# S5 taps and outputs placed inside projection blocks, weight remainder placed inside the S5 chain

**Profile.** One profiled execution on the slowest core, in us unless ns is written; L12 is line 12 of the kernel. 1 busy time (PEld: TensorE's weight loads), 2 busy tenths in 40 slices (PEclk: granted clock), 3 DMA queues, 4 the chain that ended last, 5 costly groups with the idle time before them and its releaser, 6 DMA issues.

```text
span 1420.0 us, 29230 instructions
## 1 busy us (share of the span) xinstructions
PE 1368.9 (96%) x10652; PEld 1245.6 (88%) x10652; DVE 947.2 (67%) x1593; ACT 590.4 (42%) x1455; POOL 568.5 (40%) x645
## 2 busy tenths in 40 slices
PE   6999899989989999999999999999999999999996
PEld 4899899988978888888799999999999997887675
DVE  5517786775366666788879666666665657686397
ACT  6524344345556656625544332333333326443120
POOL 3888857781033434233331443432443434000041
PEclk8999999999999999999999999999999999999998
DMA  9431444334364545432133454454444448996894
GB/s 328 138 102 47 109 106 134 104 88 151 98 217 130 164 135 165 140 122 75 67 105 114 138 164 155 151 186 168 135 138 159 147 167 328 365 374 234 281 319 163
DMA packets 184409, 234.64 MB, mean 165 GB/s; under 512 B 17708, under 2 KB 118640, under 8 KB 184304
## 3 DMA queue, kind: packets, MB, share of 16 engines
q1 hardware_dynamic: 181424, 221.52, 48.1%
q10 hardware_dynamic: 2880, 11.72, 2.1%
HBM read 170.29 MB, written 61.73 MB: 163 GB/s over the span
## 4 chain that ended last, share of the span: by engine, by line
PE 61%; DVE 5%; ACT 4%; issue 3%; DMA 2%; POOL 2%; SPq 0%; POOLq 0%; ACTq 0%; DVEq 0%
PE bank L2345 28%; PE bank L2259 13%; PE bank L305 3%; PE bank L1678 2%; PE bank L1132 2%; PE bank L1141 2%; PE bank L1638 2%; PE bank L2276 1%; PE bank L1143 1%; ACT hp L1728 1%; PE bank L1174 1%; PE bank L1165 1%; ACT vp L1279 1%; PE bank L1092 1%; PE bank L1099 1%
## 5 line engine op out<-in xcount | busy, mean ns | idle before, releaser
L2259 PE MATMUL bank<-split 128*128 128x512 f32 x924 | 213.9, 392 | 4.5 <-DVE split L2392 2.5
L2259 PEld LDWEIGHTS bank<-split 128*128 128x128 f32 x924 | 173.8, 189 | 46.7 <-DVE split L2388 6.7
L2345 PE MATMUL bank<-Tlo,rh 128*128 128x272 f32 x640 | 184.7, 289 | 0.0
L2345 PE MATMUL bank<-Thi,rh 128*128 128x272 f32 x640 | 184.2, 288 | 0.0
L2345 PE MATMUL bank<-Thi,rl 128*128 128x272 f32 x640 | 184.0, 288 | 0.0
L305 PE MATMUL bank<-hT_hi,whi 128*128 128x384 f32 (+1 forms) x504 | 166.7, 331 | 1.9 <-DVE wlo L295 1.7
L305 PE MATMUL bank<-hT_hi,wlo 128*128 128x384 f32 (+1 forms) x504 | 164.9, 327 | 0.0
L305 PE MATMUL bank<-hT_lo,whi 128*128 128x384 f32 (+1 forms) x504 | 164.7, 327 | 0.0
L2345 PE MATMUL bank<-hT_lo,rh 128*128 128x272 f32 x480 | 138.5, 289 | 0.0
L2345 PE MATMUL bank<-hT_hi,rl 128*128 128x272 f32 x480 | 138.4, 288 | 0.0
L2345 PE MATMUL bank<-hT_hi,rh 128*128 128x272 f32 x480 | 137.9, 287 | 0.0
(11 more groups left out here) (450 smaller groups left out, 3358.7 us busy)
## 6 DMA issues: line engine op xcount, KB each, us to landing
wada<-w_ada SPq DMA_DIRECT2D x12, 2048.0 KB, 8.9
raw<-w_up SPq DMA_DIRECT2D x40, 512.0 KB, 5.0
wsum<-w_down SPq DMA_DIRECT2D x11, 1024.0 KB, 5.6
wt<-wsum SPq DMA_DIRECT2D x11, 1024.0 KB, 4.0
rW<-wt SPq DMA_DIRECT2D x44, 256.0 KB, 6.6
split<-split SPq DMA_DIRECT2D x22, 512.0 KB, 5.4
wraw<-w_in SPq DMA_DIRECT2D x21, 512.0 KB, 4.3
rows<-convrow ACTq DMA_DIRECT2D x16, 577.5 KB, 3.6
```

Of the source, the lines that this page charges most:

```text
L2259: last = pe.matmul(ps[down_bank(q, r)][:], a[:, rows], w, start=(k == 0 and m == 0), stop=(k == KH - 1 and m == 2))
L2345: last = pe.matmul(ps[banks[c]][:, 0:NC], w[:, ks], a, start=(n < 3 and k == 0 and p == 0), stop=(k == 3 and p == 2), skip_group_check=True)
```

**Starting point.**

| what | value |
|---|---|
| time, median of 3 (lowest to highest) | 1422.05 us (1420.64 to 1422.45) |
| profiled execution, its own time / its span | 1421.72 us / 1420.0 us |
| TensorE busy | 1368.9 us, 96% of the span |
| VectorE / ScalarE / GpSimd busy | 947.2 / 590.4 / 568.5 us |
| mean granted TensorE clock | 0.986 of full speed |
| 145 to 159 us: TensorE busy, granted clock | 7.83 of 14 us, 0.76 |
| 207 to 216 us: TensorE busy, granted clock | 8.50 of 9 us, 1.00 |
| 264 to 275 us: TensorE busy, granted clock | 9.56 of 11 us, 1.00 |

**Reference program.**

```python
h = layer_norm(x) * (1 + sc1) + sh1                        # 1024 + 64 rows, 1024 wide
u, q, k, v, z, b_raw, a_raw = split(h @ w_in)              # the input projection
# S5 on u, 512 wide: 32 groups x 16 channels, each group one 64-dim complex state
bu = einsum('blgj,gpj->blgp', u, b)                        # into the states
hs = associative_scan(combine, (A, f * bu), axis=1)        # along positions
y  = Re(einsum('blgp,gjp->blgj', hs, c)) + d_skip * u      # outputs
y  = gelu(y); za, zb = split(y @ w_glu); y_a = za * sigmoid(zb)
# q, k, v: causal conv (width 4) + SiLU, then gated DeltaNet; z is its gate
mix = concat([y_a, y_b]) @ w_out                           # then norms and the SwiGLU FFN
```

**Modification.** K moves from between two blocks into the block after it, behind that block's first chunk; Y does the same, which for the first three batches is the first block of the next batch. In the last batch K comes behind the first chunk of the third block and Y behind that of the fourth. ScalarE's copy of the taps follows K; in the last batch the gelu moves from the end of its turn for the third block to the end of its turn for the fourth. One weight remainder per batch moves into the S5 chain on VectorE, between the sum X and the scan.

```diff
@@ -295,7 +295,7 @@
             nc.vector.tensor_tensor(wlo[:, slot, 0:width], wraw[:, slot, 0:width],
                                          whi[:, slot, 0:width].bitcast(F32), ALU.subtract).then_inc(on["w_lo"], 1)
 
-        def proj_block(e, slot, split_at, banks, bank_free, a_hi, a_lo, kt=KD, chunks=CH):
+        def proj_block(e, slot, split_at, banks, bank_free, a_hi, a_lo, kt=KD, chunks=CH, between=None):
 
             e.wait_ge(on["w_lo"], count(split_at))
             for c, (c0, cw) in enumerate(chunks):
@@ -306,6 +306,8 @@
                                                 a[:, k, c0:c0 + cw], start=(k == 0 and n == 0),
                                                 stop=(k == kt - 1 and n == 2))
                 last.then_inc(on["mm"], 1)
+                if between and c == 0:
+                    between()
 
         NU, NMAIN = NB5, 4 * NB5
         win = I["w_in"].rearrange("(k p) n -> p k n", p=P)
@@ -669,11 +671,11 @@
                     last = nc.tensor.matmul(out, Mt[:, g, :], Ud[:, g, 1:W5], start=False, stop=True)
                 last.then_inc(on["y_out"], 1)
 
-        def in_block(e, slot, n):
+        def in_block(e, slot, n, between=None):
 
             def bank_free(c):
                 e.wait_ge(on["in_evac"], count(n * 3 + (c - 2)))
-            proj_block(e, slot, n + 1, (0, 1, 2), bank_free, hT_hi, hT_lo)
+            proj_block(e, slot, n + 1, (0, 1, 2), bank_free, hT_hi, hT_lo, between=between)
 
         def first_block(e, rows):
 
@@ -760,11 +762,12 @@
             s5_rotate(dve, b, 0)
             s5_rotate(dve, b, 1)
 
-        def s5_scan(dve, b):
+        def s5_scan(dve, b, slot, hi_at):
             s5_rotate(dve, b, 2)
             dve.wait_ge(on["s5_x1"], count(b * 3 + 3))
             dve.wait_ge(on["z_read"], count(b * 3 + 3))
             dve.tensor_tensor(X[:], X[:], cG[:], ALU.add).then_inc(on["s5_x"], 1)
+            split_lo(dve, slot, hi_at)
             dve.wait_ge(on["s5_x"], count(b * 2 + 1))
             dve.tensor_copy(X[:, :, SAMP5], h0c[:, bass.ds(b * GB, GB)]).then_inc(on["s5_x"], 1)
             dve.wait_ge(on["s5_x"], count(b * 2 + 2))
@@ -2860,16 +2863,20 @@
                 in_block(pe, n % 2, n)
             def batch(b):
                 last = isinstance(b, int) and b == NB5 - 1
+                first = isinstance(b, int) and b == 0
                 for n in range(4):
-                    in_block(pe, n % 2, b * 4 + (NU + n))
+                    between = None
+                    if n == 0 and not first:
+                        between = lambda: s5_Y(pe, b - 1)
+                    if n == (2 if last else 3):
+                        between = lambda: s5_K(pe, b)
+                    if n == 3 and last:
+                        between = lambda: s5_Y(pe, b)
+                    in_block(pe, n % 2, b * 4 + (NU + n), between)
                     if n == 0:
                         s5_A(pe, b)
                     if n == 1:
                         s5_Z(pe, b)
-                    if n == (1 if last else 2):
-                        s5_K(pe, b)
-                    if n == (2 if last else 3):
-                        s5_Y(pe, b)
 
             batch(0)
             with pe.Fori(1, NB5 - 1) as b:
@@ -2974,7 +2981,7 @@
                 final, late = isinstance(b, int) and b == NB5 - 1, None
                 for at, j in enumerate(order_of(b)):
                     n, sl, r = b * 4 + (NU + at), at % 2, j % 2
-                    if at == 2 and final:
+                    if at == (2 if final else 3):
                         s5_evac_K(act, b)
                     if j < 3:
                         act.wait_ge(on["conv"], count(b * 3 + (0, -1, 1)[j]))
@@ -2983,8 +2990,6 @@
                         evac_chunks(n, put_row(rawrow[:, r, :], GAP, ACT.Copy))
                         if not (final and at == 3):
                             split_hi(act, sl, b * 32 + 16 * ((NU + at + 2) // 2 + 1))
-                        if at == 2 and not final:
-                            s5_evac_K(act, b)
                         act.wait_ge(on["hist"], count(b * 3 + (j + 1)))
                         act.wait_ge(on["in_evac"], count(n * 3 + 3))
                         act.wait_ge(on["wtap"], count(b * 3 + (j + 1)))
@@ -3004,7 +3009,7 @@
                     late = (j, sl) if j < 3 else None
                     if j == 3:
                         row_out(b, j, sl)
-                    if at == 2 and final:
+                    if at == 3 and final:
                         s5_gelu(act, b)
                 if final:
                     glu_inputs(act)
@@ -3119,15 +3124,16 @@
                         s5_out(dve, b - 1)
                     if at == 1:
                         s5_scan_first(dve, b)
-                    if at == (1 if final else 2):
-                        s5_scan(dve, b)
+                    scans = at == (1 if final else 2)
+                    if scans:
+                        s5_scan(dve, b, sl, n + 3)
                     if at == 3 and final:
                         s5_out(dve, b)
                     if j < 3:
                         dve.wait_ge(on["in_evac"], count(n * 3 + 3))
                         dve.tensor_copy(rawtail[:, bass.ds(b + 4 * j, 1), 0, :].rearrange("p a c -> p (a c)"), rawrow[:, j % 2, SEQ:SEQ + GAP]).then_inc(on["tail"], 1)
                         dve.tensor_copy(rawtail[:, bass.ds(b + 4 * j, 1), 1, :].rearrange("p a c -> p (a c)"), rawrow[:, j % 2, RAWW - GAP:RAWW]).then_inc(on["tail"], 1)
-                        if not (final and at == 3):
+                        if not (final and at == 3 or scans):
                             split_lo(dve, sl, n + 3)
                         dve.wait_ge(on["hist"], count(row + 1))
                         dve.wait_ge(on["tap0"], count(row + 1))
@@ -3143,7 +3149,7 @@
                             else:
                                 ins.then_inc(on["conv"], 1)
                         row = row + 1
-                    else:
+                    elif not scans:
                         split_lo(dve, sl, n + 3)
 
             batch(0)
```

**Predicted.** TensorE bounds the projection, but the late gelu's path through store and GLU weights sets the end: gelu 3.9 us later, table load 1.3, clock about 1, so about 6 us slower. Predicted 1428 us, range 1420 to 1433.

**Outcome.** New time over old: 1.0044, so close to no change.

The changed kernel takes 1427.38 us (median of 6 runs, 1426.23 to 1427.88) against 1421.14 us before (6 runs): ratio 1.0044, 95% interval 1.0032 to 1.0056, so about 6.2 us slower. The forecast was 1428 us.

What follows compares the result with a forecast made beforehand.

Steps and rivals of the forecast that it cites:

- That the end is set by the gelu's path, not by the projection: End of the input blocks: the moved gelu, then store and GLU weights, start the GLU near 342 us, not 338.
- The projection ends 8 us earlier, near 322 us: Projection stage on TensorE: fewer waits for cG and CA, so input blocks end near 322 us instead of 330.
- 2.5 us of low clock: Projection after the long cG wait: granted clock averages 0.76, worth some 2.5 us beyond the waits.
- the first wait for cG: First batch's Y on TensorE: waited 6.2 us before the change, should still wait some 3.5 us.
- the wait for CA in the last batch: Last batch's K on TensorE: waited 3.7 us, should still wait some 3 us, bound to GpSimd's chain behind cG.
- cG 1.5 us later: S5 chain: cG comes about 1.5 us later, and later still where the remainder must await its high part.
- The gelu ends at 328.8 us: ScalarE after the last evacuation: taps, table load, SiLU, table load, gelu; ends at 328.8 us, 3.9 us later than before.
- The first GLU matmul follows the gelu by 13.15 us, because of the queue: Start of the GLU: the earlier kernel's 13.15 us holds, since SyncE issues the store and then the GLU weights.
- The last quarter of y costs another 1.3 us: Read-back of y: its last quarter, cut 14.95 us behind the gelu, meets one more table load of 1.3 us.
- About 1 us for the clock: Start of the GLU: TensorE idles some 11 us ahead, which may lower its clock, costing about 1 us.
- The sum: Whole kernel: 3.9 + 1.3 + about 1 us gives about 6 us slower; chance of slower 0.74.

**Why the prediction was right, and where its steps missed.**

The forecast was 1428 us (1420 to 1433), slower; measured were 1427.38 us against 1421.14, ratio 1.0044 (1.0032 to 1.0056). The main cause is the one it named: the last batch's gelu moved behind ScalarE's work for the last projection block. With that move undone alone the kernel took 1421.56 us, ratio 1.0004 (0.9994 to 1.0013) to the kernel before; with that move made alone in the kernel before, 1431.72 us, ratio 1.0081. Behind the gelu stand eight store pieces on SyncE, the GLU's first weights, their split, and y_lo: TensorE waited 8.3 us in front of the GLU, where it had waited 0.56 us.

Point by point:

- **That the end is set by the gelu's path, not by the projection.** Right. The first GLU matmul was forecast near 342 us and came at 342.45 us. That the number agreed so well is luck: two errors in its terms cancelled, and the profiled execution of the changed kernel began batch 0's first S5 step 1.3 us later than that of the kernel before (107.51 against 106.25 us), ahead of anything changed.
- **The projection ends 8 us earlier, near 322 us.** Too large: it ended at 326.60 us, 3.4 us earlier than the 329.96 of before, or 4.6 us counted from batch 0's first S5 step on. (With only the gelu moved in the kernel before, the same unchanged projection took 1.6 us less in its trace, and the gain is 3.0 us against that one.) The forecast regained 5.3 us of waits and 2.5 us of low clock. Of 11.8 us of waits 8.2 stayed, not 6.5: the first wait for cG was 3.2 us (3.5 forecast), the wait for CA in the last batch 3.3 us (3 forecast), but the third batch's Y, forecast without a wait, waited 1.7 us, where it had waited 1.4. VectorE delivered that cG 159.6 us behind batch 0's first S5 step, as before (159.7): its chain had not become shorter, and TensorE, held less in the first batches, met it again. Of the clock some 1 us came back: behind the wait of 3.2 us pairs of the first batch's Y matmuls still took 0.66 us instead of 0.40 from 155.71 to 158.9 us, and that Y took 5.4 us (154.16 to 159.55) where it had taken 6.4 (151.66 to 158.10) and the second batch's takes 3.7.
- **cG 1.5 us later.** In the first batch it was 2.0 us, counted from the start of the sum in front of the moved remainder (14.6 us to cG's end before, 16.6 after). The remainder waited 0.64 us for its high part and took 2.95 us, not 1.22 as in the next batch, and the small copy behind it 1.91 us, while GpSimd was building BT. That slowness isn't new time: in the kernel before it fell on another step of the same chain, the two instructions that write `sG`, which took 6.29 us and now take 2.62. From the timelines, VectorE and GpSimd of the changed kernel first, then VectorE of the kernel before:

```profile
139.25 1.94 POOL L556 TENSOR_TENSOR BT<-bc,en 128x1024 f32<-128x1024 f32 x1 [5.46 <-DMA bc<-s5bc]
139.31 2.95 DVE L295 TENSOR_TENSOR wlo<-wraw,whi 128x1024 fp32r<-128x1024 f32 x1 [0.64 <-ACT whi L290]
142.19 1.91 DVE L772 COPY X<-h0c 128x8 f32<-128x8 f32 x1
...
150.04 2.62 DVE L746 SCALAR_TENSOR_TENSOR sG<-G,phS 64x1104 f32<-64x1104 f32 x2
...
195.78 1.22 DVE L295 TENSOR_TENSOR wlo<-wraw,whi 128x1024 fp32r<-128x1024 f32 x1
```

```profile
143.88 6.29 DVE L744 SCALAR_TENSOR_TENSOR sG<-G,phS 64x1104 f32<-64x1104 f32 x2
```

  The Trainium skill, in "SBUF — State Buffer", section "SBUF: two separate sides", says that VectorE and GpSimd share one pair of ports as an exclusive lock, held for a whole instruction, also for a VectorE instruction with two SBUF inputs while the GpSimd instruction reads SBUF. The trace agrees: the remainder began 0.06 us behind GpSimd's first instruction on BT, which ended at 141.19 us, and ended 1.07 us behind it, at 142.26 us.
- **The gelu ends at 328.8 us.** It ended at 332.3 us. (The terms of the forecast add up to 328.7.) The blocks ended 4.6 us later than forecast, 1.3 us of it from the later start of batch 0; another 1.3 us went the other way, because the SiLU in front needed no table load: no gelu had yet replaced the table. The later table load was there (1.28 us at 343.01), as forecast. The Trainium skill, in "ScalarE: Activation LUTs", section "What ACT_TABLE_LOAD costs", gives 1283 ns for the load itself; the trace's 1.28 us agrees.
- **The first GLU matmul follows the gelu by 13.15 us, because of the queue.** The mechanism was right, the size was not: behind the late gelu the same path took 10.1 us (342.45 - 332.3). In the kernel before VectorE's taps of the last row ended the wait, by the chain that ended last, but the queue's path was only some 0.3 us shorter, and with the gelu put back alone in the changed kernel the weights did end the wait and the distance was 12.9 us. What shrank is the path itself. In the kernel before the store began 0.4 us behind the gelu, since SyncE was still issuing three reads of y; its eight pieces took 4.47 us to issue; the weights landed some 4.8 us after their issue. Behind the late gelu, with those reads long issued, these three were 0.02, 3.67 and 3.19 us. SyncE's timeline of the kernel before, then of the changed one:

```profile
323.97 1.30 SPq L2776 DMA_DIRECT2D yraw<-y  x3
325.32 4.47 SPq L737 DMA_DIRECT2D y<-G  x8
```

```profile
332.34 3.67 SPq L739 DMA_DIRECT2D y<-G  x8
```

  The DMA engines' busy share while the pieces were issued was 0.95 in the kernel before, and 0.59 in the changed one; whether that is the reason wasn't tried. So a gelu forecast 3.5 us too early and a tail 3.0 us too long gave the right time.
- **The last quarter of y costs another 1.3 us.** This step failed: the quarter was not on the path. Its y_lo ended at 348.3 us and TensorE came to it at 348.98. It becomes the bound when the GLU's weights are issued ahead of the store and the gelu stays late: then TensorE waited 4.6 us for it and the kernel took 1426.37 us.
- **About 1 us for the clock.** It was 1.9: the first GLU rows took 8.04 instead of 6.10 us, at a granted clock of 0.74 over 342 to 351 us. The Trainium skill, in "TensorE: Matmul & The Clock Gate", section "Part 1: The HAM clock gate", has the clock binary, 1.2 or 2.4 GHz, by how busy the engine has lately been. The trace agrees: after 8.3 us of idling the granted clock was 0.50 over 342 to 346 us and matmuls started 0.35 us apart, and from 346.7 us on they started 0.19 us apart.
- **The sum.** 3.9 + 1.3 + 1 = 6.2 us forecast; the GLU started 4.4 us later (342.45 - 338.05) and its first rows took 1.9 us more: 6.3 us, as large as the 6.2 us between the medians. But 1.3 us of the 6.3 is the later start of batch 0; from there to the second GLU block the difference is 5.1 us (242.98 against 237.90), so the close agreement is in part luck too.

With the gelu back alone, why did the shorter projection (3.0 to 4.6 us) bring nothing? In part because two weight loads stood on SyncE behind work that follows the S5 chain. The gates' weights came behind the eight writes of Mt (5.08 us of issue); ScalarE waited 1.56 us for them, and its taps, VectorE's taps, the outputs and the gelu followed. The GLU's weights came behind the store, and TensorE waited 2.0 us in front of the GLU instead of 0.56. With the gelu back and both loads ahead, the kernel took 1417.19 us, ratio 0.9964 (0.9952 to 0.9975). With only the GLU's weights ahead the ratio was 0.9996 (0.9980 to 1.0012), which settles nothing by itself; how the gain divides between the two loads stays open. The traces explain 1.5 us of the loss with the gelu back alone (15.7 us from the gates to the second GLU block instead of 14.2); the rest stays open as well.

**What to carry to other kernels.**

When work moves on one engine, follow what other engines do only after it: here a gelu of 1.1 us carried eight store pieces, a weight load and a read-back, and its place outweighed the 3 to 4.6 us won on TensorE. Where a queue issues in program order, put loads that depend on nothing ahead of stores that wait for a chain's end. And carry the distance between two events over to another schedule with care, even where the path between them is nearly the one that ended last: add up its pieces (here the wait for SyncE, the issue of the store, the landing of the weights) and ask what else SyncE and the DMA engines will do at the new time. Here the same path took 13.15 and 10.1 us.

**What had not been expected of the hardware.**

Two things. Issuing the same eight store pieces took SyncE 4.47 us (0.56 each) in the kernel before and 4.39 to 4.64 us in the three with the gelu back, where in all four the loads of y had just been issued, but 3.67 us (0.46 each) in all three kernels with the late gelu. The GLU's first weights, issued behind the store, landed after some 4.8 us in the kernel before and 4.61 us with the gelu back alone, but after 3.19 and 3.30 us in the two kernels with the late gelu. What makes the difference wasn't tried. And the start of batch 0 varied by 3.8 us between profiled executions, ahead of anything the kernels differ in, more than most of the differences studied here: only distances within one trace, and medians of several runs, could be compared.
